# Output projection of an encoder layer: sample rows from raw weights in four column tiles, and a new order of the tiles

## The edit

The sample rows are no longer units of the projection. They are computed by `sample_out`, in float32 from the raw tile of `w_out` (no high and low parts) and from the sum of the high and low parts of the mix (`m_s`). Four chunks of the contraction go to four column tiles of 32 columns each, and VectorE adds the four partial results to the residual (`sample_rows`). There are four such calls, one for each raw tile: one within the projection before it (`pb[8]`), and three between the matmuls of the first three units. Eight units are left. The first unit begins with half of the weights and takes the first half of the second unit in between. The sample tile is routed first, then prompt tiles 0 to 3; the last prompt tile is the one that is done in two halves. At the end the pieces of `x_first` are cut smaller and the filling turns (`idle_turns`) are gone. The loads of the expert weights from the fifth on wait for unit 6 instead of unit 8, and no longer for `xg_first`.

```diff
-WO_ORDER = [(0, 0), (1, 0), (2, 0), (0, 1), (1, 1), (2, 1), (3, 0), (3, 1), (4, 0), (4, 1)]
+WO_ORDER = [(0, 0), (1, 0), (2, 0), (0, 1), (1, 1), (2, 1), (3, 0), (3, 1)]
+SAMPLE = NTILE - 1
+ROUTED = [SAMPLE, 0, 1, 2, 3]
...
-        for what in (("x_first", 0), ("turn", (NTILE - 1, 1)), ("logits", (NTILE - 1, 1)), ("x_first", NTILE - 2), ("rank", NTILE - 1),
-                     ("x_first", NTILE - 1), ("totals", 0)):
-            hook(wo[9], *what)
...
+        hook(pb[7], "m_sample", 0)
+        hook(pb[8], "srow", 0)
+        hook(pb[15], "m_sample", 1)
+        hook(pb[15], "wo_low", 1)
+        hook(pb[15], "sample_rows", 0)
+        x_bank = [bank_of[wo[5]], bank_of[wo[6]]]
+        end = NTILE - 1
+        inside = {(wo[0], 3): [("srow", 1)], (wo[1], 5): [("srow", 2)], (wo[2], 1): [("srow", 3)],
+                  (wo[3], 4): [("turn", 0)], (wo[3], 7): [("logits", 0)], (wo[4], 3): [("rank", 0)],
+                  (wo[4], 1): [("turn", 1)], (wo[4], 5): [("logits", 1)], (wo[5], 3): [("rank", 1)],
+                  (wo[5], 1): [("turn", 2)], (wo[5], 5): [("logits", 2)], (wo[6], 3): [("rank", 2)],
+                  (wo[6], 1): [("turn", 3)], (wo[6], 5): [("logits", 3)], (wo[7], 3): [("rank", 3)],
+                  (wo[7], 4): [("turn", (end, 0))], (wo[7], 7): [("logits", (end, 0))]}
+        for what in (("turn", (end, 1)), ("x_first", (0, 0, 2)), ("logits", (end, 1)), ("x_first", (0, 2, 8)), ("x_first", (3, 0, 4)),
+                     ("rank", end), ("x_first", (3, 4, 6)), ("x_first", (end, 0, 4)), ("x_first", (3, 6, 8)), ("x_first", (end, 4, 8)),
+                     ("totals", 0)):
+            hook(wo[7], *what)
...
                 if seq == 4:
-                    sp.wait_ge(s_unit, wo[8] + 1)
-                    sp.wait_ge(s_xg[0], 16)
+                    sp.wait_ge(s_unit, wo[6] + 1)
                 elif seq == 8:
-                    sp.wait_ge(s_unit, wo[9] + 1)
+                    sp.wait_ge(s_unit, wo[7] + 1)
...
             pool.wait_ge(s_sc[1], 32)
-            pool.wait_ge(s_unit, wo[7] + 1)
+            pool.wait_ge(s_unit, wo[4] + 1)
             pool.dma_start(xg_first, x_rows[0:CAP].rearrange("p (c n) -> p c n", c=KC // 2)).then_inc(s_xg[0], 16)
...
-                    if i == NTILE - 1:
-                        idle_turns(5, 3)
                 elif what == "x_first":
-                    x_first(i)
-                    if i == NTILE - 2:
-                        idle_turns(5, 3)
+                    x_first(*i)
...
+            def sample_out(k):
+
+                pe.wait_ge(s_ms, 1 + k % 2)
+                pe.wait_ge(s_raw[WO_RAW[k]], 16)
+                for g in range(LANES):
+                    last = pe.matmul(ps[TS * g:TS * g + TS, 3 + k // 2], m_s[:, LANES * (k % 2) + g], raw[WO_RAW[k]][:, 512 * g:512 * g + 512],
+                                     start=k % 2 == 0, stop=k % 2 == 1)
+                last.then_inc(s_srow, 1)
...
-                if u in (wo[0], wo[3]):
-                    pe.wait_ge(s_elo, 2 * b + 2)
+                if u == wo[0]:
+                    pe.wait_ge(s_elo, 1)
+                elif u == wo[3]:
+                    pe.wait_ge(s_elo, 4)
...
+                    steps = [(a, bank, c) for c in range(KC)]
+                    if u == wo[0]:
+                        emptied(pe, u - 2)
+                        steps[4:4] = [(1, bank_of[wo[1]], c) for c in range(4)]
+                    elif u == wo[1]:
+                        steps = steps[4:]
...
+                elif what == "m_sample":
+                    some = (slice(None), slice(LANES * i, LANES * i + LANES), slice(TP, NT))
+                    dve.wait_ge(s_ev["D"], units[pb[7 + 8 * i]]["count"])
+                    dve.tensor_tensor(m_s[:, LANES * i:LANES * i + LANES], m_hi[some].bitcast(F32), m_lo[some].bitcast(F32), ALU.add).then_inc(s_ms, 1)
+                elif what == "sample_rows":
+                    dve.wait_ge(s_srow, 2 + 2 * i + 2)
...
+                    rows = x2[0:TS, SAMPLE, 512 * i:512 * i + 512]
+                    for g in range(LANES - 1):
+                        step(dve.tensor_tensor(rows, ps[TS * g:TS * g + TS, 3 + i], rows, ALU.add))
+                    dve.tensor_tensor(rows, ps[P - TS:P, 3 + i], rows, ALU.add).then_inc(s_sadd, 1)
```

More of the change, by code:

```diff
@@ L18 @@
 TS = 32
+LANES = P // TS
 NT = TP + TS
@@ L172, in build @@
         h_s = lamt[:].rearrange("p a b -> p (a b)").rearrange("p (c t) -> p c t", t=TS)
+        m_s = h_s
         va = at("va", AT_KB, [P, NTILE, GH * DV])
@@ L227, in build @@
         xg_first = at("xg_first", AT_H + 17408, [P, KC, NT])[:, KC // 2:KC, 0:2 * P]
-        h2_u = at("h2_u", AT_H + 15232, [P, KC // 2, NT])[0:TS, :, 0:2 * P]
+        h2_u = at("h2_u", AT_H + 15232, [P, KC // 2, NT])[:, :, 0:2 * P]
         x2 = at("x2", AT_FM, [P, NTILE, D])
@@ L356, in build @@
         s_sexp, s_spr = sem("s_sexp"), sem("s_spr")
-        s_spx, s_spT, s_hpv = sem("s_spx"), sem("s_spT"), sem("s_hpv")
+        s_spx, s_spT = sem("s_spx"), sem("s_spT")
+        s_hpv = s_srow = sem("s_hpv_srow")
         s_xres = sem("s_xres")
@@ L367, in build @@
         s_into = sem("s_into")
-        s_hu = sem("s_hu")
+        s_ms = s_sadd = s_hu = sem("s_ms_sadd_hu")
         s_sc = [sem("s_sc0"), sem("s_sc1")]
@@ L441, in build @@
         wo, pb = units_of["wo"], units_of["pb"]
-        whole = [wo[WO_ORDER.index((i, 1))] for i in range(NTILE)]
+        whole = {i: wo[WO_ORDER.index((i, 1))] for i in range(NTILE - 1)}
+        last_half = wo[6]
         for k, u in enumerate((pb[10], pb[13], wo[0], wo[1])):
             hook(u, "wo_apart", k)
[L445 to L452, removed]
@@ new lines, in build @@
+        for what in (("turn", (end, 1)), ("x_first", (0, 0, 2)), ("logits", (end, 1)), ("x_first", (0, 2, 8)), ("x_first", (3, 0, 4)),
+                     ("rank", end), ("x_first", (3, 4, 6)), ("x_first", (end, 0, 4)), ("x_first", (3, 6, 8)), ("x_first", (end, 4, 8)),
+                     ("totals", 0)):
+            hook(wo[7], *what)
+        act_hooks = {wo[2]: [("turn", 0), ("sq", 0)], wo[3]: [("sq", 1), ("turn", 1)], wo[4]: [("sq", 2), ("turn", 2)],
+                     wo[5]: [("sq", 3), ("turn", 3)], wo[6]: [("early", 0), ("early", 1), ("sq", (end, 0)), ("turn", (end, 0))],
+                     wo[7]: [("sq", (end, 1)), ("root", end), ("h2", end)]}
@@ L466, in build @@
+        dve_hooks = {wo[2]: [("sample_rows", 1), ("h2", 0)], wo[3]: [("route", 0), ("h2", 1), ("slots", 0), ("route", 1)],
+                     wo[4]: [("h2", 2), ("slots", 1), ("route", 2)], wo[5]: [("h2", 3), ("slots", 2), ("route", 3)],
+                     wo[6]: [("h2_u", 0), ("early", 0), ("slots", 3), ("early", 1)],
+                     wo[7]: [("turn", (end, 1)), ("h2_u", 1), ("root", end), ("route", end), ("slots", end)]}
         dve_first = {units_of["ra"][-1]: ("gla_in",), pa[5]: ("mixp",), pa[13]: ("snorm",)}
@@ L513, in key_bank, with rows_whole @@
             return 3 + k if k < 2 else 6 + k % 2
+        def rows_whole(eng, p, part):
+            if ROUTED[p] == SAMPLE:
+                eng.wait_ge(s_sadd, 4)
+            else:
+                emptied(eng, last_half if part == 0 else whole[ROUTED[p]])
         def emptied(eng, u):
@@ L756, in _, with rows_out @@
             pool.memset(lg[:], 0.0).then_inc(s_c2, 1)
-            def rows_out(i):
+            def rows_out(p):
+                i = ROUTED[p]
                 n = TILES[i][1]
-                pool.wait_ge(s_h2, i + 1)
-                pool.wait_ge(s_slot, i + 1)
+                pool.wait_ge(s_h2, p + 1)
+                pool.wait_ge(s_slot, p + 1)
                 for k in range(2):
-                    pool.indirect_dma_start(x_rows, bass.IndirectOffsetOnAxis(slot_i[0:n, k, i:i + 1], 0), h2[i % 2][0:n],
-                                            None).then_inc(s_sc[i % 2], 16)
+                    pool.indirect_dma_start(x_rows, bass.IndirectOffsetOnAxis(slot_i[0:n, k, i:i + 1], 0), h2[p % 2][0:n],
+                                            None).then_inc(s_sc[p % 2], 16)
             def block_in(e):
@@ L997, in do @@
                     i, part = i if isinstance(i, tuple) else (i, None)
-                    n = TILES[i][1]
-                    emptied(act, wo[8] if part == 0 else whole[i])
+                    n = TILES[ROUTED[i]][1]
+                    rows_whole(act, i, part)
                     cols, acc = (slice(0, D), 40 + i) if part is None else (slice(512 * part, 512 * part + 512), 44 + 6 * part)
-                    step(act.activation(sq2[0:n, cols], x2[0:n, i, cols], ACT.Square, accum_out=stat[0:n, acc:acc + 1]))
+                    step(act.activation(sq2[0:n, cols], x2[0:n, ROUTED[i], cols], ACT.Square, accum_out=stat[0:n, acc:acc + 1]))
                     if part is None:
@@ L1019, in do @@
                 elif what == "h2":
-                    act.wait_ge(s_hu, 1)
+                    act.wait_ge(s_hu, 5)
                     act.wait_ge(s_sc[0], 64)
```

(114 more changed lines are left out.)

12 lines of the change are left out of this document (removed).

## What the kernel has to compute

```python
mix = jax.nn.sigmoid(ga) * u_a + jax.nn.sigmoid(gb) * u_b
x = x + mix @ p['w_out']                                  # 544 x 1024 by 1024 x 1024
x = x + hmoe(rms_norm(x, p['norm_ffn']), ...)             # 16 experts
...
g_logits = (hf @ w_rg + b_rg).astype(jnp.float32)         # hf: 544 rows
g_sel = jnp.argmax(g_logits, axis=-1)
e_logits = (hf @ w_re + b_re).astype(jnp.float32)...
top_v, top_i = lax.top_k(e_logits, TOP_K)                 # 2 of the 4 experts of one group
...
xb = x_pad[slot_tok]                                      # rows gathered by expert
y  = (jax.nn.silu(xi @ w_gate[e]) * (xi @ w_up[e])) @ w_down[e]
```

## The kernel as it stood

| | before |
|---|---|
| time, median of 3 | 1040.54 us (1039.47 to 1040.82) |
| profiled execution, span | 1039.2 us |
| TensorE (PE) busy | 1015.4 us, 98% |
| VectorE (DVE) busy | 660.9 us, 64% |
| ScalarE (ACT) busy | 540.9 us, 52% |
| share of the last chain | PE 87%, DVE 6%, ACT 4% |
| moved by DMA | 203.37 MB, mean 196 GB/s |

### One profiled run, no edit

One profiled execution on the slowest core, in us unless ns is written; L12 is line 12 of the kernel. 1 busy time (PEld: TensorE's weight loads), 2 busy tenths in 40 slices (PEclk: granted clock), 3 DMA queues, 4 the chain that ended last, 5 costly groups with the idle time before them and its releaser, 6 DMA issues.

```text
span 1039.2 us, 17058 instructions
## 1 busy us (share of the span) xinstructions
PE 1015.4 (98%) x7004; PEld 903.1 (87%) x7004; DVE 660.9 (64%) x995; ACT 540.9 (52%) x720; POOL 166.4 (16%) x187
## 2 busy tenths in 40 slices
PE   9999999999999999999999999999999999999995
PEld 7999999998999888888988999878778888888884
DVE  5335853453223366767675666356898998889896
ACT  6236532532223335454575543233678878887874
POOL 2313000000000123332331020013101010010171
PEclk9999999999999999999999999999999999999998
DMA  8977646436455475475364280626999999999985
GB/s 195 230 188 156 82 81 78 87 51 112 65 58 117 102 118 68 78 74 58 111 205 139 63 264 26 243 82 239 415 411 414 413 414 415 412 415 412 417 180 139
DMA packets 118748, 203.37 MB, mean 196 GB/s; under 512 B 4701, under 2 KB 62077, under 8 KB 118674
## 3 DMA queue, kind: packets, MB, share of 16 engines
q1 hardware_dynamic: 103474, 149.04, 52.9%
q0 software_dynamic: 12560, 43.73, 12.8%
q10 hardware_dynamic: 2640, 9.57, 2.3%
HBM read 174.40 MB, written 27.93 MB: 195 GB/s over the span
## 4 chain that ended last, share of the span: by engine, by line
PE 87%; DVE 6%; ACT 4%; issue 2%; POOL 0%; DVEq 0%; ACTq 0%; POOLq 0%
PE ps L1256 23%; PE ps L1258 23%; PE ps L1257 23%; PE ps L1221 6%; PE ps L1418 2%; PE ps L1432 2%; DVE e_lo L1972 1%; PE ps L1394 1%; PE ps L1533 1%; ACT w_hi L847 1%; PE ps L1378 1%; PE ps L1236 1%; PE ps L1326 1%; PE ps L1393 1%; DVE x L2286 0%
## 5 line engine op out<-in xcount | busy, mean ns | idle before, releaser
L1972 DVE TENSOR_TENSOR e_lo<-raw,e_hi 128x2048 fp32r<-128x2048 f32 x96 | 219.2, 2287 | 28.7 <-ACT e_hi L1030 28.6
L1030 ACT ACTIVATE e_hi<-raw 128x2048 fp32r<-128x2048 f32 x96 | 184.0, 1918 | 55.6 <-PE ps L1258 45.0
L1256 PE MATMUL ps<-h_hi,w_hi 128*128 128x272 f32 x632 | 186.6, 295 | 0.0
L1258 PE MATMUL ps<-h_hi,w_lo 128*128 128x272 f32 x632 | 182.3, 288 | 0.0
L1257 PE MATMUL ps<-h_lo,w_hi 128*128 128x272 f32 x632 | 181.9, 288 | 0.0
L1758 DVE TENSOR_TENSOR w_lo<-ring,w_hi 128x2048 fp32r<-128x2048 f32 (+1 forms) x40 | 72.5, 1811 | 76.6 <-ACT w_hi L847 76.6
L1256 PEld LDWEIGHTS ps<-h_hi,w_hi 128*128 128x128 f32 x632 | 119.1, 188 | 1.2 <-issue 0.7
L847 ACT ACTIVATE w_hi<-ring 128x1024 fp32r<-128x1024 f32 (+1 forms) x56 | 79.6, 1421 | 77.9 <-PE ps L1258 72.6
L1257 PEld LDWEIGHTS ps<-h_lo,w_hi 128*128 128x128 f32 x632 | 119.1, 188 | 0.2
L1258 PEld LDWEIGHTS ps<-h_hi,w_lo 128*128 128x128 f32 x632 | 118.8, 188 | 0.0
L1256 PE MATMUL ps<-w_hi,h_hi 128*128 128x256 f32 x384 | 109.4, 285 | 0.0
(11 more groups left out here) (431 smaller groups left out, 2052.8 us busy)
## 6 DMA issues: line engine op xcount, KB each, us to landing
raw<-in_w_gate_dram SPq DMA_DIRECT2D x32, 1024.0 KB, 11.2
raw<-in_w_up_dram SPq DMA_DIRECT2D x32, 1024.0 KB, 9.8
raw<-in_w_down_dram SPq DMA_DIRECT2D x32, 1024.0 KB, 10.3
ring<-in_w_in_dram SPq DMA_DIRECT2D x24, 1024.0 KB, 9.9
x_rows<-zero POOLq DMA_DIRECT2D x16, 512.0 KB, 7.2
ring<-in_w_in_dram SPq DMA_DIRECT2D x16, 512.0 KB, 8.9
xg<-x_rows POOLq DMA_DIRECT2D x15, 512.0 KB, 6.2
y_rows<-yo ACTq DMA_DIRECT2D x14, 512.0 KB, 6.5
```

The lines of the kernel that those rows point to most:

```text
L1030: act.activation(e_hi[buf][:], raw[slot][:], ACT.Copy).then_inc(s_ehi, 1)
L1256: pe.matmul(out, left[0], right[0], start=first, stop=False)
L1258: return pe.matmul(out, left[1], right[0], start=False, stop=final)
L1972: dve.tensor_tensor(e_lo[slot][:], raw[slot][:], e_hi[buf][:].bitcast(F32), ALU.subtract).then_inc(s_elo, 1)
```

## On the chip

About level: a run takes 0.16% more time than it did.

The kernel became no faster but a little slower: 1041.52 us (median of 12 executions, 1040.07 to 1042.08) against 1039.51 us for the kernel before, run beside it (median of 12). The ratio is 1.0016, with a 95% interval of 1.0009 to 1.0023. The profiled execution has a span of 1039.9 us, against 1039.2 us. The traces therefore show a loss of 0.7 us where the medians show 2.0 us.

The account below looks back on a forecast made before the run. The prediction took TensorE as the limit, busy for all 11.00 us of a stretch mid-projection. Its terms, -7.3, -1 and +1.5 us, summed to -6.8 us, about 1033.7 us, with a range of 1030 to 1038 us.

Parts of the forecast that it names:

- sample units out and column tiles in: Output projection: two sample units removed (11.1 us), four calls added (3.6 to 4 us), net -7.3 us.
- stall at the entry: Projection's entry: splitting the first unit saves TensorE's idle wait for the second weight tile's low part, -1 us.
- given back behind the projection: At the end: 1.5 us added by the last half tile's wait, expert input read back later, and a 128-row last scatter.
- Column tiles run side by side: In the sample-row calls, four float32 matmuls of 512 columns overlap: 1.0 us at most a round.
- The rival: Sample-row calls: four column tiles run one after another, 16 us against 11.1 us removed, about 1045 us; chance of slower 0.06.
- The projection gets shorter: Output projection: 11.1 us of sample units removed, 3.6 to 4 us of calls added, about 1 us saved at entry.
- the late addition: End of the projection: the last half tile, turned right after its matmuls, waits about 1 us for its addition.
- the read-back beside the weight loads: Behind the projection: expert input read back (3.8 us), behind scatters of 5.1 us, comes relatively later, now beside weight loads.
- the larger last scatter: Behind the projection: the last scatter has 128 rows instead of 32; part of the 1.5 us added.
- That time saved in the projection reaches the end: From 840 to 880 us the chain of waits is TensorE's matmuls alone, so saved time should reach the end.

## Afterwards

### Why the prediction was wrong

The forecast was 1033.7 us, a gain of 6.8 us from 1040.54 us, made of three terms: sample units out and column tiles in (-7.3 us), a stall at the entry saved (-1 us), and 1.5 us given back behind the projection. It gave a chance of 0.07 to a time within 0.2% of before, where the measured one lies. The measured time is 1041.52 us against 1039.51 us.

- **Column tiles run side by side: right.** Four float32 matmuls of 512 columns in four column tiles took 0.99 to 1.07 us together. The rival, that they run one after another at 16 us for the four calls, did not come true (with the other terms its total would be 1045.9 us, not about 1045). The Trainium skill, page "TensorE: Matmul & The Clock Gate", section "Why this matters for your kernels", says that matmuls with few output rows run at the same time when each is placed on its own group of 32 output partitions. The traces agree.
- **The projection gets shorter: right.** The stretch from its first matmul to its last fell from 70.7 to 63.1 us, by 7.6 us.
- **The stall at the entry: right, and paid for.** The matmuls of the projection now follow the last product before it without a gap, where TensorE had stood 0.89 us. But the first call of the sample rows, placed in the projection before, waited 0.85 us for its operand and ran 1.07 us, so the projection began 0.45 us later. At its end the changed kernel led by 7.2 us, against 8.3 us forecast.
- **What is given back behind the projection: the term that failed.** It was set at 1.5 us and measured 8.1 us (in the traces a lead of 7.2 us at the end of the projection turned into a lag of 0.9 us in expert 1). The items were named (the late addition, the read-back beside the weight loads, the larger last scatter), but they were priced as small additions to TensorE's time. The price should have been taken from the rows of expert 1 (the second of the 16 experts), which a chain of scatter, landing and read-back brings at its own time, whatever TensorE saves. That time saved in the projection reaches the end was read from the chain between 840 and 880 us, which is matmuls alone; this wait lies ahead of it, at 738.5 us.

**The main cause** is that chain. TensorE needs expert 1's rows right after the products of expert 0. In the kernel before the last scatters had 32 rows, were issued at 725.8 and 727.0 us and took 5.4 us to land, and the transposes of expert 1's rows began at 739.35 us without a wait. The read-back had landed at about 738.8 us (issued at 732.64 us, 6.2 us to landing), so that path already had only some 0.5 us of slack, which the trace of before would have shown. In the changed kernel the last scatters were issued 3 us earlier, but had 128 rows and took 7.7 us beside expert weight loads, of which eight had been issued from 703.7 to 715.7 us. In the kernel before, too, eight loads were issued ahead of the end of these scatters, from 712.7 to 727.2 us; what is new there is the size. The read-back began at 732.14 us, 0.5 us earlier than before. Thus TensorE, 3.3 us ahead at the first matmul of expert 0, could be only 0.8 us ahead at these transposes.

That it is the cause is shown by two runs from two sides. With only 32 rows in the last scatter, it took 5.4 us beside the same loads, the transposes began at 736.49 us without a wait, and the kernel took 1037.4 us, 4.1 us less. With all rows scattered, but the weight loads from the ninth on held until the last scatter had landed, that scatter took 3.3 us instead of 7.7 us, the transposes began at 735.88 us instead of 738.51 us, and the kernel took 1038.56 us, 3.0 us less. These 4.1 and 3.0 us are a part of the 7.8 us between the forecast and the measured time. The Trainium skill, page "DMA: Bandwidth & Descriptors", section "Issuing engines are not separate DMA queues", says that transfers started by ScalarE, SyncE or GpSimd run on the same 16 DMA engines and interleave. The trace agrees: GpSimd's scatter took 3.3 us or 7.7 us, depending on what SyncE had issued ahead of it.

**The clock added to the loss.** The forecast had no term for it. In the 46 us from 706 to 752 us the granted clock was 0.85 on average in the changed kernel and 0.96 before: (0.96 - 0.85) x 46 us = 5.1 us of full-speed work at most, while the additional standing still in the same stretch is 3.4 us (5.0 against 1.6 us). The clock was at its lower level of 1.2 GHz for 6.8 us in the tail of the projection, after TensorE had stood 1.58 us for the addition of the last half tile, and for 6.8 us again from 740 us on, after it had stood 1.44 us for expert weights and 1.83 us for expert 1's rows. The Trainium skill, page "TensorE: Matmul & The Clock Gate", section "Part 1: The HAM clock gate", names these two levels, 1.2 and 2.4 GHz, the lower one after the array has been idle. The traces agree on the levels (stretches at 0.50 and at 1.00). That a stop lets the clock fall they show only in part: in the kernel before it was down for 3.4 us from 742.8 us on, with TensorE busy from 736.5 us to there and no stop longer than 0.98 us ahead of that.

The two slow stretches did not weigh the same. With the stop before the last turn (the transposes of the last half tile) filled with idle transposes, the kernel took 1043.46 us, no less: the stop moved to the rows of the experts, and so did the half clock, since what is saved in the tail is waited for at expert 1's rows. The stretch behind that wait had nothing to absorb it: 6.8 us at half clock against 3.4 us before are 1.7 us of full-speed work, and between the transposes of expert 1's and expert 2's rows a lead of 0.8 us became a lag of 0.65 us. Whether filling the last wait as well, ahead of expert 1's transposes, would keep the clock up was not tried, so the share of the clock alone isn't separated from that of the wait.

**Where the rest of the forecast gain is.** With 32 rows in the last scatter, the stop before the last turn filled and the weight loads waiting again for the read-back, the kernel took 1034.84 us, 6.7 us less than the changed kernel and 4.7 us less than the 1039.56 us of the kernel before beside it (ratio 0.9945, 0.9928 to 0.9961). The same two edits without the small scatter gave 1043.80 us. So the projection's saving was real, and the late transfer kept it from the end. But this kernel leaves out 96 rows of every expert but the first; the fill together with the held weight loads, which would keep all rows, was not tried.

The order of the row tiles is what made that transfer large: the tile done last is also the one scattered last, and it is now a prompt tile of 128 rows instead of the sample tile of 32. That TensorE waited 1.58 us before the last turn comes from VectorE, which began 2.28 us of splitting expert weights at 709.55 us, 0.4 us before the last half tile was complete, and added it only at 711.75 us. Moving that split was not tried, and neither was moving the one behind the wait of 1.44 us for expert weights.

### What to carry to other kernels

When the engine with the most work is made faster, look at what it waits for next and when that is ready on its own: list the first wait on a transfer behind the change and its slack in the trace of before. A small late transfer (here a scatter of 0.5 MB) that shares the DMA engines with bulk prefetch should be given way to; holding four of the bulk loads back until it has landed cost nothing that shows here: with them held TensorE was busy for all 35 us from 765 to 800 us, at full clock. And price each stop of TensorE by more than its length, since the clock may be down behind it.

### What the runs showed of the hardware

- Stops of 1.8 to 4.1 us for expert 1's rows, with a stop of 1.4 to 1.5 us some 3 us of work ahead of them, were followed by 6.8 to 13.7 us at half clock, although TensorE was busy again for all of that time: 12.00 of 12.00 us at 0.56 from 740 to 752 us with the stop before the last turn filled and the weight loads waiting for the read-back. That a slow stretch can be several times as long as the stop ahead of it was not expected. A stop doesn't always leave one: with the weight loads held until the last scatter, TensorE stood 1.53 us up to 733.0 us, and the clock was 1.00 from 720 to 770 us.
- A scatter of 128 rows of 4 KB took 3.3 us from issue to landing with the weight loads held back and 7.7 to 8.5 us beside them; one of 32 rows still took 5.4 us beside them. More than half of the 7.7 us of the larger scatter was due to the loads beside it (7.7 against 3.3 us).
